# Weight tiles in memory with a row pitch of 8704 bytes in place of 8192

### What does this kernel compute?

```python
xn = rmsnorm(x, norm_g); memn = rmsnorm(mem, mem_norm_g)
(s_u, s_z, c_h, c_b, c_c, c_z, a_q, a_k, a_v, a_z, m_q, m_z) = split(xn @ w_in)
y_ssm  = ssm_branch(s_u, ..., w_glu) * silu(s_z)
y_conv = conv_branch(c_h, c_b, c_c, conv_w) * silu(c_z)
y_att  = swa_branch(a_q, a_k, a_v, ...) * silu(a_z)
y_mem  = mem_branch(m_q, memn, w_mem_kv, ...) * silu(m_z)
for b, y in enumerate((y_ssm, y_conv, y_att, y_mem)):
    merged += sigmoid(xn @ w_merge[b] + b_merge[b]) * (y @ w_branch[b])
return x + merged @ w_out
```

### Which lines change?

The tensor `in_stream` gets 128 more float32 (512 bytes) behind each row of 2048. The host fills them with zeros, and the kernel takes a view of the tensor without them, so that the transfers read the same 8192 bytes of each row. Rows start 8704 bytes apart in place of 8192, and tiles 1,114,112 bytes apart in place of 1,048,576. `in_w_out` and all else stay as they are.

```diff
+ROW_GAP = 128
...
-    stream = dram("in_stream", (shared, P, UNITS * UC))
+    stream = dram("in_stream", (shared, P, UNITS * UC + ROW_GAP))[:, :, 0:UNITS * UC]
...
     stream = tiles([unit(g, i) for g, i in units[:shared]])
+    stream = np.pad(stream, ((0, 0), (0, 0), (0, ROW_GAP)))
```

### Where does the old version spend its time?

How to read it: one execution, slowest core, us unless ns; L and a number is a source line. 1 busy time by engine, 2 the same in 40 slices (tenths; PEclk the granted TensorE clock), 3 DMA queues, 4 the chain that set the end, 5 groups by cost and what they waited for, 6 DMA issues and landing times.

```text
span 691.5 us, 7081 instructions; the slowest of 8 cores (685.5 to 691.5 us)
## 1 busy us (share of the span) xinstructions
PE 594.4 (86%) x3030; PEld 224.7 (33%) x3030; DVE 118.5 (17%) x194; ACT 80.8 (12%) x151; POOL 147.4 (21%) x203
## 2 busy tenths in 40 slices
PE   1687999999898999999998999968777899986676
PEld 0232333333232344335432346513223123231123
DVE  3011223000211000103000001000691901030100
ACT  1021200001101430021000223201000001010000
POOL 5206006400303010150000011089582520000000
PEclk9999999999999999999999999999999999999999
DMA  8999999999999999999999999999999999999995
GB/s 256 344 337 345 340 328 327 349 343 342 339 327 346 345 344 340 329 321 343 345 343 321 343 341 347 336 332 340 339 339 343 329 336 322 333 290 334 351 344 216
DMA packets 32576, 229.36 MB, mean 332 GB/s; under 512 B 4176, under 2 KB 4496, under 8 KB 5152
## 3 DMA queue, kind: packets, MB, share of 16 engines
q1 hardware_dynamic: 31248, 226.83, 96.4%
q10 hardware_dynamic: 1088, 1.00, 0.6%
q0 software_dynamic: 208, 1.08, 0.5%
HBM read 228.61 MB, written 0.31 MB: 331 GB/s over the span
## 4 chain that ended last, share of the span: by engine, by line
DMA 60%; PE 38%; DVE 1%; issue 0%; ACT 0%; SPq 0%; DVEq 0%
DMA raw<-in_stream 55%; PE acc L582 17%; PE acc L615 10%; DMA raw<-in_w_out 3%; PE side L687 2%; PE acc L604 2%; PE acc L586 2%; PE side L711 1%; DMA xs_prm<-in_x_own_t 1%; PE side L726 1%; PE acc L597 0%; PE acc L808 0%; PE acc L593 0%; DVE part L1140 0%; PE side L746 0%
## 5 line engine op out<-in xcount | busy, mean ns | idle before, releaser
L582 PE MATMUL acc<-raw,xs_prm 128*64 128x512 f32 x1088 | 266.3, 611 | 45.0 <-DMA raw<-in_stream 37.5
L582 PEld LDWEIGHTS acc<-raw,xs_prm 128*64 128x64 f32 x1088 | 66.9, 137 | 199.6 <-issue 120.5
L615 PE MATMUL acc<-raw,m_cols 128*128 128x512 f32 x128 | 59.1, 604 | 7.1 <-DMA raw<-in_stream 7.1
L615 PE MATMUL acc<-raw,x_own 128*128 128x512 f32 x96 | 48.5, 600 | 3.2 <-DMA raw<-in_stream 3.2
L1421 POOL TENSOR_TENSOR tab<-decay,cosines 128x512 f32<-128x512 f32 x4 | 5.1, 1268 | 157.6 <-PE side L726 111.5
L615 PEld LDWEIGHTS acc<-raw,m_cols 128*128 128x128 f32 x128 | 23.0, 189 | 42.1 <-issue 35.7
L615 PE MATMUL acc<-raw,x_lo 128*128 128x512 f32 x64 | 34.2, 616 | 2.8 <-DMA raw<-in_stream 2.8
L615 PEld LDWEIGHTS acc<-raw,x_own 128*128 128x128 f32 x96 | 17.6, 190 | 29.1 <-issue 24.1
L1300 DVE TENSOR_TENSOR_SCAN own_w<-ssm_par,own_z 128x64 f32<-128x64 f32 x64 | 26.9, 495 | 0.2 <-POOL own_z L1503 0.2
L432 POOL TENSOR_SCALAR stat<-stat 128x2 f32<-128x2 f32 (+2 forms) x5 | 1.0, 196 | 109.6 <-ACT junk L928 46.1
L582 PE MATMUL acc<-raw,y_conv 128*64 128x512 f32 x64 | 15.5, 604 | 9.3 <-DMA raw<-in_stream 9.3
(11 more groups left out here) (285 smaller groups left out, 497.5 us busy)
## 6 DMA issues: line engine op xcount, KB each, us to landing
raw<-in_stream SPq DMA_DIRECT2D x204, 1024.0 KB, 21.5
raw<-in_w_out SPq DMA_DIRECT2D x7, 1024.0 KB, 11.8
mem_rows<-in_mem SPq DMA_DIRECT2D x1, 2048.0 KB, 18.6
x_rest<-in_x_rest_t SPq DMA_DIRECT2D x1, 1536.0 KB, 28.4
bc<-in_ssm_bc POOLq DMA_DIRECT2D x1, 1024.0 KB, 11.6
raw<-in_w_out SPq DMA_DIRECT2D x2, 512.0 KB, 9.8
xs_prm<-in_x_own_t SPq DMA_DIRECT2D x1, 697.0 KB, 5.9
bias<-line_copies ACTq DMA_DIRECT2D x8, 64.0 KB, 6.8
```

Of the source, the lines that this page charges most:

```text
L582: last = pe.matmul(acc[half[h], g.banks[0], :], y[:, i, :], w[h], start=first, stop=final and not g.gate)
L615: last = pe.matmul(acc[:, b, :], a, w[k], start=kt == 0, stop=kt == g.kts - 1)
```

### What were the times without the change?

| | before |
|---|---|
| time, median of 3 runs | 695.97 us |
| the profiled execution, its own time | 693.27 us |
| its span, slowest core (7) | 691.5 us |
| spans of the eight cores | 685.5 to 691.5 us |
| granted TensorE clock, mean of a core | 0.985 to 0.997 |
| TensorE busy | 594.4 us (86%) |
| VectorE, ScalarE, GpSimd busy | 118.5, 80.8, 147.4 us |

### What happened to the run time?

The kernel needs nearly the same time, 0.48% less.

The changed kernel takes 692.98 us (median of 5 runs, 692.50 to 694.13) where the kernel before takes 695.97 us (5 runs, 695.54 to 697.87). The ratio is 0.9952 with a 95% interval of 0.9937 to 0.9968: faster by 3.3 us by that ratio, with 2.2 to 4.4 us in the interval; the two medians alone are 3.0 us apart.

A forecast was written before the change was run, and what follows sets the result against it. The prediction took the weights' transfer rate as the bound: 204 tiles at 339 GB/s take 631 us. With no change in work and 0 to 2 us gained from better-spread reads, it forecast 694.5 us, range 683 to 704 us.

The forecast's parts named there:

- The kernel is held by the rate at which the weights come in: Whole kernel: weight transfers bound it, at 339 or 340 GB/s, engines busy share 1.00, 55% of the chain that ended last.
- the queue seldom waits for a buffer: Weight ring: a buffer nearly always waits for its data, about seven 1 MB tiles queued, 21.5 us from issue to landing.
- The change adds no byte, no packet and no instruction: Weight transfers: packets stay 8192 bytes, 26112 of 32576 being weight packets; only where rows start in memory moves.
- The one term that can alter is the rate: Weight stream: 204 tiles at 339 GB/s take 631 us, so one per cent of rate is 6.3 us.
- a steady 339 to 340 GB/s: Two long stages: different tiles read at 340 and 339 GB/s, so no hint that equal offsets within 8192 bytes cost anything.
- 0 to 2 us from a slightly better spread of the reads, hence 694.5 us: Weight reads: no change in work and a gain of 0 to 2 us, giving 694.5 us.
- The way to the slower side: Weight reads: rows no longer join into one megabyte, costing 1.5% of rate, 9.5 us, 705 us; slower by over 0.3%: 0.24.
- The other rival: 16 transfer engines starting rows at equal offsets collide less: 2% more rate, 683 us; faster by over 0.3%: 0.38.

### Why was the prediction right in its direction and range, and wrong in its mechanism?

**The main cause.** The gap makes the kernel about 3 us faster (692.98 against 695.97 us, ratio 0.9952) because the transfers of the weight tiles end sooner, and they do so without a higher steady rate. With all computation taken out and only the 204 tile transfers left, pitch 8192 took 643.19 us and pitch 8704 took 639.69 us, 3.5 us less, at 342 and 341 GB/s from 20 to 600 us. What did change is evenness: each tile is transferred in sixteen parts, and these parts, and the eight cores among themselves, stayed closer together. At pitch 8192 the parts of a tile landed 2.4 us apart early and 9.6 us apart late; at 8704 it was 7.3 us late. A tile can be used only when its last part is there, so the slowest part sets the time. On the slowest core's span, as a mean of four executions, the saving is 3.6 us (641.8 to 638.2 us): 1.6 us of it is the mean of the cores (638.6 to 637.0 us), and 2.0 us is that the slowest core lies less far over that mean.

That evenness is what turns into time is the best reading and not proven in full. For it speak that at pitch 8192 the four cores whose parts drifted 11.6 to 13.4 us apart had spans of 639.3 to 641.0 us and the four at 6.0 to 8.1 us had 633.8 to 639.0 us, and that the average part was done no sooner with the gap (625.5 us against 624.8) while the last part on the slowest core was (631.3 against 633.1). Against it stands that the drift alone does not rank the layouts: 64 KB put behind each tile, with its rows left 8192 bytes apart, gave 5.7 us and took as long as pitch 8704 with 7.3 us. Rows 16384 bytes apart, and so tiles 2 MB apart, gave the least, 5.3 us, and took 642.68 us, with its average part done 2.9 us later than at pitch 8192. In the whole kernel the drift late in the run was 9.6 us before and 7.8 us after, and 8.1 us in an execution of the changed kernel at a clock of 0.98 to 0.995, so the lower clock of the first is not needed to explain it; that last execution ran on a slower chip.

The trace agrees with what the Trainium skill states in "DMA: Bandwidth & Descriptors", section "Why a DMA increments its semaphore by 16 and not by 1": a transfer runs on up to 16 engines that finish independently, and only the full 16 means that all data has landed. Here each tile left 16 landing records, 2.4 us apart from first to last early and 9.6 us late.

**"The kernel is held by the rate at which the weights come in": right in the main.** Weight transfers led the chain that ended last with 55% before, and with 53% in an execution of the changed kernel at a clock of 0.98 to 0.995. The profile of the first execution after showed 33 to 44% on its eight cores, but at a clock of 0.96 to 0.98, and on core 7 TensorE was busy for all of the time from 100 to 200 us. The clock is the likely reason for that shift; the execution with 53% ran on a chip with a lower rate (334 GB/s from 20 to 600 us), so it doesn't prove it. One reading of the prediction was wrong: that the queue seldom waits for a buffer. In the kernel before, SyncE waited for TensorE to free a buffer for over 500 of the 691.5 us, and for landings for 55.8 us. The transfer engines had work all the same (busy share 1.00 from 100 to 200 us), with about seven tiles queued. Two of those waits and the one for landings, as us in total, times and the longest in us:

```profile
SPq L521 <- PE acc L582: 349.8, 129, 11.6
SPq L521 <- PE acc L615: 86.2, 20, 6.2
SPq L515 <- DMA raw<-in_stream: 55.8, 20, 5.6
```

**"The change adds no byte, no packet and no instruction": right.** 32576 packets, 229.36 MB and 7081 instructions on both sides.

**"The one term that can alter is the rate", 6.3 us for each per cent: this is the step that failed.** With the transfers alone the steady rate was 341 GB/s with the gap and 342 without, which by that step would be no gain. What altered was how evenly it was shared out, which a mean over sixteen engines cannot show. The prediction took a steady 339 to 340 GB/s as a sign that equal offsets cost nothing; the records of single landings would have shown parts of one tile 9.6 us apart late in the run, in the trace of the kernel before.

**"0 to 2 us from a slightly better spread of the reads, hence 694.5 us": right in sign, too small.** It was 3.3 us by the ratio, with 2.2 as the lower end of the interval. The forecast gave 0.38 each to a gain over 0.3% and to no change; the gain was 0.48%. So the direction was barely called, and that it came is in part luck, since the reason given, a better rate, did not. The range of 683 to 704 us is 21 us wide for an effect of 3 us and would have held almost any outcome; its upper end even leaves out the 705 us of the slower way that the prediction itself names.

**The way to the slower side, broken-up reads costing 1.5% of the rate or 9.5 us: did not come.** With only the transfers left, rows that touch and a gap behind each tile took 639.65 us, and a gap behind each row 639.69 us, so breaking a megabyte into 128 pieces of 8192 bytes cost nothing there. In the whole kernel, on pairs of neighbouring cores that were both granted a clock of 0.975 or more, the gap behind each row (697.3 us) was even better than that behind each tile (698.3 us, errors 0.2 each; 700.0 without a gap).

**The other rival, engines that start at equal offsets collide, 2% more rate and 683 us: half right.** The rate did not rise and 683 us did not come. That the offset matters is shown by four layouts of the transfers alone: tiles 1 MB apart 643.19 us, 2 MB apart (pitch 16384) 642.68 us, 1,114,112 bytes apart 639.69 us (gap behind each row) and 639.65 us (gap behind each tile). With the transfers alone it is the distance between tiles, 64 KB more than 1 MB, that saves, and the rows may keep their 8192. In the whole kernel that distance brought 1.8 us and the gap behind each row 2.8 us, so there the pitch of the rows seems to add 1.0 us, with an error of 0.3 us. No distance other than these three was run. A reading that fits, and that no run here proves: a part is 8 rows or 64 KB, and at tile distances of a power of two the same transfer engine reads the same offsets every time, so that a slower place always burdens the same engine, while 64 KB more hands it on to the next engine with each tile. The records do not name the engine of a part. It also leaves pitch 16384 unexplained, where the parts drifted least (5.3 us) and the average part came 2.9 us later.

The Trainium skill, "DMA: Bandwidth & Descriptors", section "Latency and other measured facts", states that copies between tensors in HBM reach 207 GB/s at a row pitch of 512 KiB, 164 at 2 MiB and 103 at 4 MiB, and that 4 KiB more of pitch on the last gives 214. No run here had such a pitch. At a pitch of 8 KB no run here showed a loss of steady rate (342 and 341 GB/s without and with the gap); what the pad changed is evenness.

**Open.** Why a distance of 1 MB plus 64 KB keeps the parts closer together. Whether the place of the other tensors has a part: with all of the gap at the end of the tensor, the same kind of pairs took 699.4 us against 700.0 before, with an error of 0.5 us. And how much of the whole kernel's gain is waits of TensorE on the last part: the two profiled executions, 693.27 us before and 694.13 us after, differ in clock and do not show the gain, so their waits can't be compared.

### What carries over to other kernels?

Where a long stream of equal tiles bounds a kernel, look beside the GB/s at how far apart the parts of one tile land, early and late: here 2.4 and 9.6 us. If the tiles lie at distances of exactly 1 or 2 MB, try one part's share more from tile to tile: here 64 KB on 1 MB saved 3.5 us of 643 with the transfers alone, as a gap behind each row or behind each tile, and about 3 us of 696 in the whole kernel as a gap behind each row. Before a changed chain or landing time is put down to a change, compare the granted clock of the two executions.

### What did the runs show of the hardware?

- The sixteen parts of a tile, issued by one instruction, drift apart in a stream that keeps the transfer engines busy, from a mean of 2.4 us to 9.6 us within 600 us, and on the worst core to 16 us (transfers alone, pitch 8192, core 0, near the last tiles), while the rate of a core stays at 341 or 342 GB/s.
- Cores on which nothing but the transfers ran ended between 633.8 and 641.0 us at pitch 8192, and between 636.1 and 639.4 us at pitch 8704, in the profiled executions (one each).
- Chips differ by more than the change: pairs of cores at a clock of 0.975 or more took 700.0 us for the kernel before on one chip and 690.3 us on another.
- A kernel that is bound by transfers still depends on TensorE's clock: on one chip, pairs of cores granted about 0.91 took 712.5 us (15 pairs, error 1.1 us) where those at 0.975 or more took 700.0 us.
